# A third early z block, shift products once for both groups, latent values ahead of the first scores, and output products ahead of the last two heads' transposes

## The chip, the core and the metric

The kernel runs on one core of a Trainium2 chip. TensorE (PE) multiplies, VectorE (DVE) and ScalarE (ACT) evict, scale and normalise, GpSimd (POOL) does some element-wise work, and SyncE (SP) issues the DMAs. The metric is the device time of one execution in microseconds (us); the time quoted is the median of three runs.

## What is computed

Two groups of 512 tokens (a prompt and a sample, width 1024) go through the same two-layer trunk. Layer 0 has multi-head latent attention and a two-dimensional neighbourhood attention side by side under a SiLU gate, layer 1 is a bidirectional mLSTM with a SiLU gate `z`. Both layers start with an RMS norm whose scale and shift come from a condition vector.

```python
def trunk(x, c, g_norm, w_ada, b_ada, g_final, even_p, odd_p):
    for l in range(DEPTH):
        mod = jax.nn.silu(c) @ w_ada[l] + b_ada[l]
        shift, scale, gate = jnp.split(mod, 3, axis=-1)
        h = rmsnorm(x, g_norm[l]) * (1 + scale[:, None, :]) + shift[:, None, :]
        ...
        x = x + gate[:, None, :] * out
    return rmsnorm(x, g_final)

def even_mixer(h, w_in0, g_q, g_kv, w_uq, w_ukv, rpb, w_out0):
    q_lat, kv_lat, k_rope, na_q, na_k, na_v, gate = split(h @ w_in0)
    o_mla = mla(q_lat, kv_lat, k_rope, g_q, g_kv, w_uq, w_ukv)   # 8 heads, full softmax
    o_na = neighbourhood_attn(na_q, na_k, na_v, rpb)             # 8 heads, 8 x 16 window
    return (concatenate([o_mla, o_na], axis=-1) * silu(gate)) @ w_out0

def odd_mixer(h, w_in1, conv_w, conv_b, w_q, w_k, w_v, w_gate, b_gate, g_mh, skip, w_out1):
    xm, z = jnp.split(h @ w_in1, 2, axis=-1)                     # 16 + 16 blocks of 128 columns
    xc = silu(centred_conv(xm, conv_w, conv_b))
    ...                                                          # q, k, v, gates, scan both ways
    return ((norm(hs) + skip * xc) * silu(z)) @ w_out1
```

## The kernel before

**Tiling.** Activations lie with features on the 128 partitions and the 512 tokens along the free axis. Every large product runs over blocks of 128 output columns. A block's weights (1024 x 128, 512 KB) come by one DMA into a ring of three slots; `act_split` (ACT, line 523) writes a rounded copy `w_hi` and `dve_split` (DVE, line 535) the remainder `w_lo`, into one of two pairs of buffers. So a block can be split only when the block two before it is done. `three` (lines 553 to 555) issues hi x hi, hi x lo and lo x hi, and a block is 8 such steps, 24 products of 128 x 512. 81 blocks per group are streamed by SP in one order (`stream_weights`, line 548), each issue waiting until the slot's last user was split.

**Order of the work.** The program is written out by hand: for each engine and group the same stages follow one another, the instructions of an engine run in the order in which they are written, and semaphores join the engines. Per group: projections of layer 0 (stage a), latent projections (b), attention (c), output projection of layer 0 and the start of layer 1 (d), then the up-projection (16 blocks `xm`, then the `z` blocks), the scan, and the output projection of layer 1.

**Attention.** `score_pair(j)` (line 1095) makes the scores of one head for half of the queries, DVE takes the maximum (line 1211), ACT the exponential (line 1259), POOL multiplies by the reciprocal sum (line 1274), `turn` (line 1130) transposes on PE, ACT and DVE copy the transposes out (lines 1249 and 1233), and `values_of_two` multiplies by the values. The loop on PE has 28 turns: in turn i it writes scores i, transposes i - 3 and, in odd turns, the values of i - 4. `latent_values(m)` (six products) makes the values of the MLA heads for 128 tokens; it stands behind score pair m for m = 0 to 3, and ACT copies its result out (line 1243) ahead of the exponentials of the same turn. The last two of the 24 transposed tiles have no scores behind them. `out0` (the first block of the output projection) fills in there with three of its eight steps, ahead of the last `values_of_two`.

**Early z.** Layer 1 needs the mean square of the updated `x`, then `rstd`, then `h`. While these are made, PE does two z blocks from `y`, which is `x` times the scale without `rstd`: the product is multiplied by `rstd` afterwards (line 1415), and the shift's part is added as a bias. That bias is a product of the weights with the shift vector, two columns (its rounded part and the remainder, `shl`), made in lines 1308 and 1309 in each of the 16 steps of the two blocks. `dve_h` and `act_h` (lines 580, 585, 591) make `h` in eight parts, with the splits of the first two `xm` blocks in between; `pe_first_two` runs these two blocks interleaved.

**In the xm loop** ACT copies `xm` out of PSUM (line 1398), splits the weights two blocks ahead and applies SiLU to the block before (line 1405); DVE splits (line 535) and runs five taps of the convolution (lines 1422 and 1427). After every second block PE does eight gate products (line 1441). The two early z are stored by SP (line 1481), and only behind these stores does SP issue the weights from the fifth `xm` block on.

## Time and profile before

| what | before |
|---|---|
| median of three runs | 1512.5 us (1511.76 to 1519.93) |
| the profiled execution | 1513.49 us |
| its span, first to last instruction | 1511.7 us |
| mean granted TensorE clock | 0.995 |
| PE busy | 1463.7 us, 97% of the span |
| DVE, ACT, POOL busy | 56%, 45%, 24% |
| DMA | 174.27 MB, mean 115 GB/s |

A row of the timeline gives the start, the time from the first start to the last end of a merged run of instructions, the engine and line, the tiles (out<-in) and the count; in brackets stands how long the engine was idle just before and which instruction ended that. The ends of matmuls are modelled: a 128 x 512 product shows 0.39 us but the next one starts 0.23 us after it, so times on PE are read from start to start. "SPq" is the queue of the engine that issues the DMAs.

### The profile page before, as it was taken

To read this page: it belongs to the slowest core of one execution; us is meant where nothing else is said; L and a number is where in the kernel's file an instruction comes from. 1 tells how busy PE (TensorE), PEld (TensorE's weight loads), DVE (VectorE), ACT (ScalarE), POOL (GpSimd) and SP (SyncE) were. 2 spreads that over 40 slices of the span, in tenths; PEclk is the share of its full clock that TensorE was granted. 3 is DMA by queue.
4 is the path that set the end of the run, shared out by engine and by line. 5 is a ranking of instruction groups with operands and counts; after the bars stand their busy time and mean duration, and the time that the engine had idled before them with its cause. 6 is when DMAs were issued, how large, how long until landed. Compare 5 with 4: busy or idle time off the path is not lost.

```text
span 1511.7 us, 18941 instructions
## 1 busy us (share of the span) xinstructions
PE 1463.7 (97%) x7188; PEld 1117.8 (74%) x7188; DVE 852.8 (56%) x1523; ACT 678.3 (45%) x1170; POOL 355.3 (24%) x448
## 2 busy tenths in 40 slices
PE   8999999999999999999999999999999999999996
PEld 5677765678777787878887886567867778787885
DVE  7523345755885527884443345575588651789423
ACT  3323446645433435543543344674443353555233
POOL 2011023431200023755110002342120002376311
PEclk9999999999999999999999999999999999999999
DMA  9566732224332331116234443221432333111531
GB/s 382 200 214 215 256 117 85 64 56 132 102 94 84 126 104 49 43 48 230 86 127 130 126 125 98 84 57 57 140 98 86 96 113 115 52 42 31 181 97 69
DMA packets 54618, 174.27 MB, mean 115 GB/s; under 512 B 6000, under 2 KB 7408, under 8 KB 52224
## 3 DMA queue, kind: packets, MB, share of 16 engines
q1 hardware_dynamic: 54528, 173.07, 35.7%
q8 instruction: 57, 0.93, 0.3%
q14 instruction: 33, 0.27, 0.1%
HBM read 149.94 MB, written 23.10 MB: 114 GB/s over the span
## 4 chain that ended last, share of the span: by engine, by line
PE 81%; DVE 8%; ACT 5%; DMA 3%; issue 2%; POOL 1%; SPq 0%; DVEq 0%; ACTq 0%; POOLq 0%
PE ps L553 21%; PE ps L554 21%; PE ps L555 21%; PE ps L1095 4%; PE ps L1130 2%; PE ps L1149 2%; PE ps L1618 1%; PE ps L1601 1%; DMA at<-w_ada 1%; DVE w_lo L535 1%; PE ps L302 1%; PE ps L1652 1%; PE ps L1441 1%; PE ps L1112 1%; DMA at<-z_kept 1%
## 5 line engine op out<-in xcount | busy, mean ns | idle before, releaser
L535 DVE TENSOR_TENSOR w_lo<-at,w_hi 128x1024 fp32r<-128x1024 f32 x160 | 199.0, 1244 | 355.2 <-ACT w_hi L523 355.2
L523 ACT ACTIVATE w_hi<-at 128x1024 fp32r<-128x1024 f32 x162 | 169.4, 1046 | 122.6 <-PE ps L555 121.1
L553 PE MATMUL ps<-h_e_hi,w_hi 128*128 128x512 f32 x480 | 190.8, 398 | 7.8 <-DVE w_lo L535 7.8
L555 PE MATMUL ps<-h_e_hi,w_lo 128*128 128x512 f32 x480 | 187.1, 390 | 0.0
L554 PE MATMUL ps<-h_e_lo,w_hi 128*128 128x512 f32 x480 | 186.9, 389 | 0.0
L553 PE MATMUL ps<-h_a_hi,w_hi 128*128 128x512 f32 x384 | 153.6, 400 | 1.8 <-DVE h_a_lo L585 1.0
L554 PE MATMUL ps<-h_a_lo,w_hi 128*128 128x512 f32 x384 | 150.2, 391 | 0.0
L555 PE MATMUL ps<-h_a_hi,w_lo 128*128 128x512 f32 x384 | 150.1, 391 | 0.0
L553 PEld LDWEIGHTS ps<-h_e_hi,w_hi 128*128 128x128 f32 x480 | 90.0, 188 | 43.7 <-DVE at L1427 11.7
L555 PEld LDWEIGHTS ps<-h_e_hi,w_lo 128*128 128x128 f32 x480 | 90.1, 188 | 19.3
L554 PEld LDWEIGHTS ps<-h_e_lo,w_hi 128*128 128x128 f32 x480 | 90.2, 188 | 18.3 <-issue 0.5
L1274 POOL TENSOR_SCALAR at<-at,at 128x256 f32<-128x256 f32 (+1 forms) x128 | 75.6, 606 | 104.9 <-DVE at L1227 104.9
L553 PE MATMUL ps<-u_h_hi,w_hi 128*128 128x512 f32 x256 | 100.2, 391 | 0.0
L555 PE MATMUL ps<-u_h_hi,w_lo 128*128 128x512 f32 x256 | 99.6, 389 | 0.0
L554 PE MATMUL ps<-u_h_lo,w_hi 128*128 128x512 f32 x256 | 99.6, 389 | 0.0
L1427 DVE SCALAR_TENSOR_TENSOR at<-ps,at,at 128x510 f32<-128x510 f32 (+1 forms) x128 | 95.9, 749 | 4.5
L553 PEld LDWEIGHTS ps<-h_a_hi,w_hi 128*128 128x128 f32 x384 | 72.4, 189 | 29.4 <-issue 11.1
L1529 POOL TENSOR_TENSOR at<-at,at 128x512 f32<-128x512 f32 x16 | 22.9, 1452 | 290.0 <-DMA at<-a_rows 290.0
L555 PEld LDWEIGHTS ps<-h_a_hi,w_lo 128*128 128x128 f32 x384 | 72.4, 188 | 15.4
L554 PEld LDWEIGHTS ps<-h_a_lo,w_hi 128*128 128x128 f32 x384 | 72.4, 189 | 14.9 <-issue 0.7
L565 POOL TENSOR_TENSOR at<-at,at 128x512 f32<-128x512 f32 x24 | 37.9, 1581 | 135.4 <-ACT at L1853 92.9
L1095 PE MATMUL ps<-at,at 96*128 96x512 f32 x128 | 62.2, 608 | 5.0 <-DVE at L974 3.8
(289 smaller groups left out, 2972.8 us busy)
## 6 DMA issues: line engine op xcount, KB each, us to landing
at<-blocks_in SPq DMA_DIRECT2D x162, 512.0 KB, 3.7
at<-w_ada SPq DMA_DIRECT2D x32, 512.0 KB, 4.6
at<-w_ada SPq DMA_DIRECT2D x8, 1024.0 KB, 18.1
at<-xs SPq DMA_DIRECT2D x4, 2048.0 KB, 10.5
z_kept<-at SPq DMA_DIRECT2D x32, 256.0 KB, 2.2
at<-z_kept SPq DMA_DIRECT2D x32, 256.0 KB, 2.9
sg_kept<-at SPq DMA_DIRECT2D x16, 256.0 KB, 4.5
at<-sg_kept SPq DMA_DIRECT2D x16, 256.0 KB, 2.7
```

Source lines behind the costliest of these rows:

```text
L523: act.activation(whi[:, n % PAIRS, :, cols], wring[:, n % SLOTS, :, cols], ACT.Copy).then_inc(sem("w_hi"), 1)
L535: dve.tensor_tensor(wlo[:, n % PAIRS], wring[:, n % SLOTS], whi[:, n % PAIRS].bitcast(F32), ALU.subtract)\
L553: pe.matmul(o, stationary[0], moving[0], start=first, stop=False)
L554: pe.matmul(o, stationary[0], moving[1], start=False, stop=False)
L555: return pe.matmul(o, stationary[1], moving[0], start=False, stop=final)
L565: pool.tensor_tensor(acc, acc, sqb[:, c % 2], ALU.add).then_inc(sem("sq_added"), 1)
L1095: last = pe.matmul(ps(s_bank(j) + e), qcat[0:QK, u, m * P:(m + 1) * P], kcat[0:QK, u], start=True, stop=True)
L1130: last = pe.transpose(ps(4 + q)[:, col:col + P], Pt[:, j % 4, m, k * P:(k + 1) * P], ident)
L1149: last = pe.matmul(ps(6 + n % 2)[64 * e:64 * e + 64, 2 * P * half:2 * P * half + 2 * P], vmla[:, s, 2 * n + e], PT[(j - 1 + e) % 4][:, 2 * ...
L1274: last = pool.tensor_scalar(p, p, rinv[:, n:n + 1], 1.0, ALU.mult, ALU.mult)
L1427: dve.scalar_tensor_tensor(y[:, lo:hi], src[:, lo + d:hi + d], vb("convw", t * IC + c), y[:, lo:hi], ALU.mult, ALU.add).then_inc(sem("e_co ...
L1529: pool.tensor_tensor(chunks(Am[d], P), chunks(Abc[:, d], P), mask, ALU.subtract)\
```

## The change

1. `N_ZEARLY = 3`: three z blocks run from `y` instead of two, the third into PSUM bank 3, and the later z loop runs over 13 blocks instead of 14. The marks of the gate work in that loop (`F_PART`, `F_SCAN`, `F_A`, `F_COLS`) move up by one with it. The split of the third early block and of the first two `xm` blocks stand at other places among the parts of `h`. The third early z has no buffer of its own: its normalisation on DVE, its SiLU on ACT and its store stand in turn 1 of the `xm` loop.
2. The shift products run in group 0 only, with four columns (rounded part and remainder for both groups), in the 24 steps of its three early blocks. Group 1 uses the bias kept from group 0.
3. `latent_values(0)` and `(1)` stand ahead of the first score pair, `(2)` and `(3)` behind score pairs 0 and 2. The third goes to bank 5.
4. Two steps of `out0` stand ahead of the transposes of tile 22, and two instead of three ahead of the last values.

```diff
-B_ZEARLY, B_XM, B_Z, B_OUT1 = 33, 35, 49, 65
+N_ZEARLY = 3
+B_ZEARLY, B_XM, B_Z, B_OUT1 = 33, 33 + N_ZEARLY, 49, 65
...
-            act.activation(shl[:, :, 0], mod[:, 1, 0:DC, g], ACT.Copy).then_inc(sem("shl"), 1)
+                act.activation(shl[:, :, 0:G], mod[:, 1, 0:DC, :], ACT.Copy).then_inc(sem("shl"), 1)
...
-        V_BANK = (6, 7, 6, 7)
+        V_BANK = (6, 7, 5, 6)
...
-                if m >= 2:
-                    pe.wait_ge(sem("b_v"), at("b_v", m - 1))
+                if m == 3:
+                    pe.wait_ge(sem("b_v"), at("b_v", 1))
+                elif m < 2:
+                    pe.wait_ge(sem("b_act"), at("b_act", (2, 4)[m]))
...
                     if j == 0:
                         pe.wait_ge(sem("b_kn_act"), at("b_kn_act", 4))
+                        pe.wait_ge(sem("b_v"), at("b_v", 3))
...
+            for m in range(2):
+                latent_values(m)
             for i in range(HALVES + LV):
                 if i < MLA_END:
                     score_pair(i)
-                    if i < TM:
-                        latent_values(i)
+                    if i in (0, 2):
+                        latent_values(2 + i // 2)
                 elif i < HALVES and i % 2 == 0:
                     score_quad(i)
+                if i in (HALVES + LT - 2, HALVES + LV - 1):
+                    for k in (0, 1) if i < HALVES + LT else (2, 3):
+                        out0(pe, 0, k)
                 if LT <= i < HALVES + LT:
                     turn(i - LT)
-                if i == HALVES + LV - 1:
-                    for k in range(3):
-                        out0(pe, 0, k)
                 if i >= LV and i % 2:
                     values_of_two(i - LV)
-            for j, part in ((0, range(3, 7)), (1, range(3)), (0, (7,)), (1, range(3, DC))):
+            for j, part in ((0, range(4, 7)), (1, range(3)), (0, (7,)), (1, range(3, DC))):
...
-            for c in range(2):
+            for c in range(N_ZEARLY):
...
-                    o = ps(Z_BANK + 2)[:, 2 * c:2 * c + 2]
-                    pe.matmul(o, w[0], shl[:, k], start=(k == 0), stop=False)
-                    pe.matmul(o, w[1], shl[:, k], start=False, stop=(k == DC - 1))
-                    last = three(pe, ps(Z_BANK + c), w, (y_E[0][:, k], y_E[1][:, k]), k == 0, k == DC - 1)
+                    if g == 0:
+                        o = ps(BIAS_BANK)[:, 2 * G * c:2 * G * (c + 1)]
+                        pe.matmul(o, w[0], shl[:, k], start=(k == 0), stop=False)
+                        pe.matmul(o, w[1], shl[:, k], start=False, stop=(k == DC - 1))
+                    last = three(pe, ps(Z_BANK[c]), w, (y_E[0][:, k], y_E[1][:, k]), k == 0, k == DC - 1)
...
-            act_h(act, 1, 1, h_E, range(2))
+            act_split(act, B_XM - 1)
+            act_h(act, 1, 1, h_E, range(3))
             act_split(act, B_XM)
-            act_h(act, 1, 1, h_E, range(2, 7))
+            act_h(act, 1, 1, h_E, range(3, 7))
             act_split(act, B_XM + 1)
...
                 act_split(act, B_XM + c + PAIRS)
                 if c >= 1:
                     act_silu(act, c - 1)
+                if c == 1:
+                    early_silu(2)
...
-            dve_h(dve, 1, 1, h_E, xT, {2: B_XM, 7: B_XM + 1})
+            dve_h(dve, 1, 1, h_E, xT, {1: B_XM - 1, 4: B_XM, 7: B_XM + 1})
...
             for c in range(IC):
+                if c == 1:
+                    early_z(2)
...
             stream_weights(sp, B_XM + 2 - SLOTS)
-            for c in range(2):
+            for c in range(N_ZEARLY):
                 sp.wait_ge(sem("z_sg"), at("z_sg", c + 1))
                 sp.dma_start(z_kept[c], sz[:, c % 2]).then_inc(sem(f"z_out{c % 2}"), 16)
             stream_weights(sp, B_Z + 2 - SLOTS)
```

Place 1, PE at the start of attention, before: line 1095 is a score pair (one head, two query tiles), lines 553 to 555 with `ukv_hi` and `ukv_lo` as moving tiles are the latent values.

```order
L1095 MATMUL ps<-at_4096_109,at_4096_108 128x512 x2
L553 MATMUL ps<-ukv_hi,lat_hi 128x512
L554 MATMUL ps<-ukv_lo,lat_hi 128x512
L555 MATMUL ps<-ukv_hi,lat_lo 128x512
L553 MATMUL ps<-ukv_hi,lat_hi 128x512
L554 MATMUL ps<-ukv_lo,lat_hi 128x512
L555 MATMUL ps<-ukv_hi,lat_lo 128x512
L1095 MATMUL ps<-at_4096_109,at_4096_108 128x512 x2
L553 MATMUL ps<-ukv_hi,lat_hi 128x512
```

The same place on PE after (the lines are one to three further down):

```order
L554 MATMUL ps<-ukv_hi,lat_hi 128x512
L555 MATMUL ps<-ukv_lo,lat_hi 128x512
L556 MATMUL ps<-ukv_hi,lat_lo 128x512
L1098 MATMUL ps<-at_4096_109,at_4096_108 128x512 x2
L554 MATMUL ps<-ukv_hi,lat_hi 128x512
L555 MATMUL ps<-ukv_lo,lat_hi 128x512
L556 MATMUL ps<-ukv_hi,lat_lo 128x512
L554 MATMUL ps<-ukv_hi,lat_hi 128x512
L555 MATMUL ps<-ukv_lo,lat_hi 128x512
L556 MATMUL ps<-ukv_hi,lat_lo 128x512
L1098 MATMUL ps<-at_4096_109,at_4096_108 128x512 x4
```

Two latent values now stand wholly ahead of the first score pair, one behind it, and score pairs 1 and 2 follow one another.

Place 2, PE behind the last scores, before: line 1168 is the neighbourhood values of two tiles, line 1130 transposes (eight for each tile, here tiles 21 and 22).

```order
L1168 MATMUL ps<-at_1024_94,at_2048_104 64x8x16
L1168 MATMUL ps<-at_1024_94,at_2048_104 64x8x2x8
L1130 MATMUL ps<-at_1842_49,at_4096_89 128x128 x16
L1168 MATMUL ps<-at_1024_91,at_2048_104 64x8x2x8
L1168 MATMUL ps<-at_1024_91,at_2048_104 64x8x16
```

The same place on PE after; the rows with `o_d` are output products:

```order
L1172 MATMUL ps<-at_1024_94,at_2048_104 64x8x2x8
L1134 MATMUL ps<-at_1842_49,at_4096_89 128x128 x8
L554 MATMUL ps<-o_d,w_hi 128x512
L555 MATMUL ps<-o_d,w_hi 128x512
L556 MATMUL ps<-o_d,w_lo 128x512
L554 MATMUL ps<-o_d,w_hi 128x512
L555 MATMUL ps<-o_d,w_hi 128x512
L556 MATMUL ps<-o_d,w_lo 128x512
L1134 MATMUL ps<-at_1842_49,at_4096_89 128x128 x8
L1172 MATMUL ps<-at_1024_91,at_2048_104 64x8x2x8
```

Six output products now stand between the transposes of tile 21 and those of tile 22.

Place 3, SP's queue from the output projection into the xm loop, before, with what each issue waits for: `blocks_in` are weight blocks, `z_kept` the stores of z, `x_kept` that of `x`.

```order
L548 DMA at_3072_66<-blocks_in 128x1024 [waits w_lo] x8
L1348 DMA x_kept<-at_4096_61 128x4096 [waits x_upd]
L548 DMA at_3072_66<-blocks_in 128x1024 [waits w_lo]
L1481 DMA z_kept<-at_1024_150 128x512 [waits z_sg] x2
L548 DMA at_3072_66<-blocks_in 128x1024 [waits w_lo] x16
```

The same piece of SP's queue after:

```order
L549 DMA at_3072_66<-blocks_in 128x1024 [waits w_lo] x8
L1359 DMA x_kept<-at_4096_61 128x4096 [waits x_upd]
L549 DMA at_3072_66<-blocks_in 128x1024 [waits w_lo] x2
L1507 DMA z_kept<-at_1024_150 128x512 [waits z_sg] x3
L549 DMA at_3072_66<-blocks_in 128x1024 [waits w_lo] x16
```

The sixteen weight blocks, the first of which is the fifth `xm` block as before, now wait behind three stores of z instead of two.

## Rows read from the trace of the kernel before

**Rows 1.** The page: busy time of the engines, and the chain that ended last.

```profile
PE 1463.7 (97%) x7188; PEld 1117.8 (74%) x7188; DVE 852.8 (56%) x1523; ACT 678.3 (45%) x1170; POOL 355.3 (24%) x448
PE 81%; DVE 8%; ACT 5%; DMA 3%; issue 2%; POOL 1%; SPq 0%; DVEq 0%; ACTq 0%; POOLq 0%
```

**Rows 2.** Who PE waited for: us in total, times, longest us.

```profile
PE ps L553 <- DVE w_lo L535: 8.5, 9, 1.3
```

**Rows 3.** Timeline of DVE in the output projection, one row for each block.

```profile
351.94 0.75 DVE L1323 SCALAR_TENSOR_TENSOR at<-ps,at,at 128x512 f32<-128x512 f32 x1 [2.40 <-PE ps L555]
...
357.38 0.75 DVE L1323 SCALAR_TENSOR_TENSOR at<-ps,at,at 128x512 f32<-128x512 f32 x1 [2.40 <-PE ps L555]
```

**Rows 4.** Timeline of PE, group 0, start of attention: score pairs 0 and 2.

```profile
221.45 1.96 PE L1095 MATMUL ps<-at,at 96*128 96x512 f32 x4 [1.49 <-DVE at L974]
...
228.73 1.98 PE L1095 MATMUL ps<-at,at 96*128 96x512 f32 x4 [0.85 <-ACT at L1259]
```

**Rows 5.** Timeline of PE, group 1, the same place.

```profile
937.53 0.39 PE L555 MATMUL ps<-lat_hi,ukv_lo 128*128 128x512 f32 x1
940.24 2.58 PE L1095 MATMUL ps<-at,at 96*128 96x512 f32 x4 [2.33 <-DVE at L974]
...
943.04 0.63 PE L554 MATMUL ps<-ukv_lo,lat_hi 128*128 128x512 f32 x1
943.47 0.63 PE L555 MATMUL ps<-ukv_hi,lat_lo 128*128 128x512 f32 x1
```

**Rows 6.** Timeline of ACT, group 1, ahead of the first exponential.

```profile
941.41 2.44 ACT L942 ACTIVATE at<-ps 64x512 f32<-64x512 f32 x4
...
945.23 0.60 ACT L1243 ACTIVATE at<-ps 128x512 f32<-128x512 f32 x1 [1.15 <-PE ps L555]
```

**Rows 7.** Busy time by stretch; the eighth figure, after POOL's, is PE's granted clock.

```profile
940.00:945.00 5.00, 4.76 (x10) 2.92 (x11) 2.70 (x4) 3.91 (x8) 0.00 (x0) 0.66 0.33 104
```

**Rows 8.** Timeline of PE, group 0, tail of attention.

```profile
307.59 1.06 PE L1130 MATMUL ps<-at,at 128*128 128x128 f32 x8 [1.36 <-ACT at L1249]
...
311.37 0.48 PE L553 MATMUL ps<-o_d,w_hi 128*128 128x512 f32 x1
...
313.62 2.01 PE L1168 MATMUL ps<-at,at 128*64 128x128 f32 x24
```

**Rows 9.** Timeline of PE, group 0, early z and the first three xm blocks.

```profile
357.18 0.17 PE L1308 MATMUL ps<-shl,w_hi 128*128 128x2 f32 x1
...
358.10 0.16 PE L1308 MATMUL ps<-shl,w_hi 128*128 128x2 f32 x1
...
373.63 0.39 PE L553 MATMUL ps<-h_e_hi,w_hi 128*128 128x512 f32 x1
...
379.39 0.50 PE L553 MATMUL ps<-h_e_hi,w_hi 128*128 128x512 f32 x1 [1.32 <-DVE w_lo L535]
...
387.76 0.47 PE L553 MATMUL ps<-h_e_hi,w_hi 128*128 128x512 f32 x1 [1.26 <-DVE w_lo L535]
```

**Rows 10.** Timeline of DVE, group 0: first part of h, reduction behind its last, splits.

```profile
365.54 1.42 DVE L580 SCALAR_TENSOR_TENSOR at<-at,at,at 128x512 f32<-128x512 f32 x2 [3.92 <-ACT at L1386]
...
381.46 0.15 DVE L1412 TENSOR_REDUCE at<-ps 128x2 f32<-128x4 f32 x1
...
386.39 1.23 DVE L535 TENSOR_TENSOR w_lo<-at,w_hi 128x1024 fp32r<-128x1024 f32 x1 [3.58 <-ACT w_hi L523]
...
391.33 1.22 DVE L535 TENSOR_TENSOR w_lo<-at,w_hi 128x1024 fp32r<-128x1024 f32 x1
```

**Rows 11.** Timeline of ACT, group 0: SiLU of the early z and the next split.

```profile
382.30 1.28 ACT L1395 ACT_TABLE_LOAD   x1 [1.53 <-DVE at L1415]
...
385.31 1.05 ACT L523 ACTIVATE w_hi<-at 128x1024 fp32r<-128x1024 f32 x1
```

**Rows 12.** Weight blocks issued from 360 to 400 us: time from issue to landing.

```profile
DMA to landing us min/median/max: 3.5/4.1/5.0
```

**Rows 13.** The page, DMA issues: KB each, median us to landing.

```profile
at<-w_ada SPq DMA_DIRECT2D x8, 1024.0 KB, 18.1
```

More of the change, by code:

```diff
@@ L131, in trunk @@
     bif = take(2)
-    shl = take_r("shl", 2 * DC).rearrange("p (k s) -> p k s", s=2)
-    zb = take(2)
+    shl = take_r("shl", 2 * G * DC).rearrange("p (k s) -> p k s", s=2 * G)
+    zb = take(N_ZEARLY * G)
     Gt = chunks(take(IC * P), P)
@@ L1295, in d_tensor @@
         def d_tensor(pe):
-            for c in range(2):
+            for c in range(N_ZEARLY):
                 b = B_ZEARLY + c
                 wait_split(pe, b)
-                pe.wait_ge(sem("x_upd"), at("x_upd", 5 + c))
-                if c == 0:
+                pe.wait_ge(sem("x_upd"), at("x_upd", 5 + Z_BANK[c]))
+                if c == 0 and g == 0:
                     pe.wait_ge(sem("x_upd"), at("x_upd", 7))
@@ L1393, in act_up @@
             for c in range(2):
-                act.wait_ge(sem("z_norm"), at("z_norm", c + 1))
-                act.activation(sz[:, c], sz[:, c], ACT.Silu, bias=zb[:, c:c + 1]).then_inc(sem("z_sg"), 1)
+                early_silu(c)
             for c in range(IC):
@@ L1482, in e_sync @@
             stream_weights(sp, B_Z + 2 - SLOTS)
-            for c in range(2, IC):
+            for c in range(N_ZEARLY, IC):
                 stream_weights(sp, min(B_Z + c + 2, B_OUT1) - SLOTS)
@@ L1692, in e_tensor @@
             pe_up(pe)
-            for c in range(2, IC):
+            for c in range(N_ZEARLY, IC):
                 z_block(c)
-                if c == 3:
+                if c == F_PART - 1:
                     pe_gates(pe, IC - 2)
-                if c == 4:
+                if c == F_PART:
                     pe_gate_sum(pe)
@@ L1777, in e_scalar @@
             act_up(act)
-            for c in range(2, IC):
-                if c == 2:
+            for c in range(N_ZEARLY, IC):
+                if c == N_ZEARLY:
                     act_silu(act, IC - 1)
-                if c == 4:
+                if c == F_PART:
                     act.wait_ge(sem("f_pe"), at("f_pe", 1))
@@ L1786, in e_scalar @@
                     act.wait_ge(sem(f"z_out{c % 2}"), at(f"z_out{c % 2}", 16 * (c // 2)))
[L1787 removed]
+                act.activation(sz[:, c % 2], up_bank(IC + c - N_ZEARLY), ACT.Silu).then_inc(sem("z_sg"), 1)
                 if c < IC - 1:
                     act_split(act, B_Z + c + PAIRS)
[L1790 removed]
+                if c == F_PART + 1:
                     act.wait_ge(sem("f_row"), at("f_row", 1))
@@ L1969, in e_vector @@
             dve_up(dve)
-            for c in range(2, IC):
-                if c == 5:
+            for c in range(N_ZEARLY, IC):
+                if c == F_PART + 1:
                     gate_rows()
```

51 lines of the change are left out of this document (31 added, 20 removed).

## The prediction

> **What bounds the kernel now.** I read the page first: PE is busy for 97% of the span and carries 81% of the chain that ended last [rows 1]. So the time is PE's work plus PE's waits, and an edit is worth what it takes from either; DVE, ACT and POOL count only where PE waits for them. Then I read who PE waited for (its longest entry, nine waits for split weights, is only 8.5 us [rows 2]) and the timeline of PE at the places that the diff touches, from start to start. The unit is one block of 24 products, 5.44 us, as the distance of two evictions in the output projection shows [rows 3]: 0.227 us a product, 0.68 a step of three. Last I followed the engine that ends each wait. All of it is for one execution of 1513.49 us (span 1511.7, 1.8 around it), 1.0 above the median of 1512.5; I take the sum off the median.
>
> **Part 1, shift products.** In the early z blocks a step with its two shift products begins 0.92 us after the step before it [rows 9], without them 0.68: a pair costs 0.24. Before, each group has 16 steps, 32 pairs in all; after, group 0 has 24 and group 1 none. That is 1.9 us more in group 0, 3.8 less in group 1, **-1.9 in all**. Four columns instead of two I take at the same price: the first of a pair is followed by a product of another weight tile, and its 0.17 us is far shorter than a 512-column product's 0.39 [rows 9]. A rule speaks against this price. The row shows 0.12 us for each tiny product; the Trainium skill (TensorE: Matmul & The Clock Gate, Back-to-back issue gap) gives 1 to 64 columns about 60 cycles, some 25 ns, and as an estimate from it the sixteen products saved would be 0.4 us, the sum 1.5 less. The same page (LDWEIGHTS) prices a weight load by its columns, 107 ns for 128, which is what the row agrees with: here every product loads its own weights.
>
> **Part 2, the third early z.** It moves 24 products forward, so its work costs nothing by itself. What it buys is time for h. Before, the two xm blocks behind the early z take from 373.63 to 387.76, 14.1 us for 10.9 us of work: 3.25 us lost, nearly all in two waits of 1.32 and 1.26 for split weights [rows 9]. What is late next?
>
> Group 0: the third block ends at 373.6 + 5.44 + 8 x 0.24 = 381.0, two xm blocks end at 391.9. DVE's parts of h ran from 365.5 to 381.5 with two splits [rows 10]; a third split (1.2) and its waits bring their end to about 386, well ahead of the last steps that need them. But the third xm block's split cannot start until the first xm block is done, four steps before the second ends, at 389.2 plus some 0.25 of tail; a copy (0.5), then from the split on ACT to the product 2.45 (385.31 to 387.76 [rows 9, 11]) give 392.4. PE waits 0.45. Gain 2.8.
>
> Group 1 has no shift products, so its three blocks take 18.05 us where two took 16.45: PE arrives only 1.6 us later, at 386.1 with both xm blocks done (times of group 0). The parts of h start 1.0 earlier (four pairs fewer ahead of the mean square), and with the third split end at about 381.0. Behind them stand the normalisations, a table load, two SiLU, a copy and the split: 6.3 us from 381.46 to 387.76 [rows 9 to 11], so 387.2: PE waits 1.1. Gain 2.15. Together **-4.95**; bounds 3.2 (each wait as long as one of before) to 6.5 (none).
>
> **Part 3, SP's queue.** The third store of z waits for an SiLU that now stands in turn 1 of the xm loop, and the weights of the fifth xm block are queued behind it; before, they were issued behind the second. In times of before: the first convolution ends at 391.33 [rows 10], normalisation on DVE 0.65, two SiLU on ACT 0.65 each in its wake, a store's issue 0.4: the load goes out at 393.1 instead of 385.3. It lands 4.1 us later (3.5 to 5.0 [rows 12]), at 397.2. ACT, in order, stands at this split: 1.05 for it, 0.7 for the SiLU of block 1 behind it, 398.9. The gate products of PE behind the fourth xm block need that SiLU; the block ends at 387.76 + 10.88 = 398.64. PE waits 0.3, at the ends of the landing 0 or 1.2. The normalisation also sits ahead of DVE's next split, which PE needs at 393.2: 391.33 + 0.65 + 1.2 = 393.2, so 0.1 more. **+0.8 in both groups** (0 to 2.6). DVE needs 4.94 us a block there [rows 10], below PE's 5.44, and catches up.
>
> **Part 4, latent values first.** Group 0: PE stood idle for 1.49 us ahead of the first scores and 0.85 ahead of score pair 2 [rows 4]. Three of four latent values now run ahead of the latter. But score pair 2 waits for the first exponential, which ACT starts only behind its copies of the keys and a table load, not behind PE; I leave it at 228.73. What goes is the six products of the third latent value from behind it: 6 x 0.227 = 1.36; the new idle time ahead of score pair 2 is about 1.8 us. Group 1: there ACT also waited 1.15 us for the first latent value, having ended its keys at 943.87, with a shift copy of 0.2 in between [rows 6]. Both go, so the first exponential is 1.36 earlier: 2.7 in all. **-4.1.** Score pair 1 now waits on ACT's first two key copies, at 942.65 in group 1 (half of 2.44 [rows 6]), and gets there later.
>
> **Part 5, output products at the tail.** The transposes of tile 22 waited 1.36 us for ACT's copy of tile 21, behind the last exponentials [rows 8]. Two steps of the output block, six products, 1.36 us, fill it: their weights and inputs are long ready, and they delay nothing on ACT. Nine products there took 2.25 us ahead of the last values [rows 8]; six will take 1.6, and three fewer follow. **-1.36 in each group, -2.7.** If ACT's copy came earlier too, nothing would be hidden; if the last gated tile is late by what the values start earlier, half: bounds 1.3 and 2.7. I take 2.7, the row being the wait itself.
>
> Sum: -1.9 - 4.95 + 0.8 - 4.1 - 2.7 = -12.85. 1512.5 - 12.85 gives **1499.7 us**. In the later z loop the gate work keeps its distance to the start of the loop, the decay rows lose one block of slack; I cost that at nothing.
>
> **Rivals.** (a) *PE's clock falls in the new idle time.* In group 1 the wait of 2.33 us ahead of the scores was followed by a granted clock of 0.66 over 5 us [rows 5, 7], with products 0.43 apart, the lower level, 1.2 GHz; behind waits of 1.49 and 1.36 no such rows follow [rows 4, 8]. The Trainium skill (TensorE: Matmul & The Clock Gate, What's actually happening) calls the throttled state the default that activity releases, which agrees. The new idle times ahead of score pair 2 are 1.8 and 2.2 us, between these. About eight products and pairs at half rate cost some 1.6 us, now in front of nothing that hides them: 1501.3 with one group, 1502.9 with both. (b) *The weight load is later than rows 12 say*: each us beyond 3.8 goes straight to PE in both groups; at twice the share 1503 to 1507. (c) *Slower than before*: the same load, queued with the store of z and the next block, at 11 us and more: 4.1 + (12.85 + 0.8) / 2 = 10.9 is where it decides. The nearest row that far is a 1024 KB load at 18.1 [rows 13], which would give 1527; no 512 KB row comes near. (d) *The moved latent values buy nothing*, since score pair 2 waits for ACT either way and the exponentials become the bound: 1503.8. Against it, PE shows no wait between pair 3 and the neighbourhood heads. (e) *Tiny products at the page's 25 ns*: 1501.2; the row speaks against it.
>
> **Numbers.** Forecast 0.60; (a) 0.17, (b) 0.09, (c) 0.03, (d) 0.06, (e) 0.02; 0.03 that several gains fail at once and it ends within 0.5% (7.6 us, about what a measurement of this kernel can tell from no change), near 1508. Range 1497.0 (no wait left in part 2, no cost in part 3) to 1505.0 (a in both groups with part 3 at its upper end). Faster by over 0.5% means below 1504.9: all of the forecast, (a), (d), (e) and a third of (b), 0.88; same (the rest of (b) and the several at once) 0.09; slower (c) 0.03.
>
> **What would show it.** Right: no idle time ahead of line 1098's first row and about 2 us ahead of its third pair; no wait at the transposes of tile 22; both xm waits for split weights gone but one short one ahead of the third xm block; 48 rows of tiny products in group 0 and none in group 1; the fifth xm block's load issued some 8 us later against the third block's start. Wrong: a clock below 1 behind score pair 2, a wait of PE for the gates or for the fifth xm block of over 1.5 us, or new waits late in the z loop where the decay rows have lost their slack.

## The result

| | before | after |
|---|---|---|
| median of 20 executions each | 1518.16 us (1510.34 to 1522.26) | 1503.12 us (1498.16 to 1510.73) |
| ratio, 95% interval | | 0.9923 (0.9906 to 0.9941) |
| the profiled execution, its span | 1513.49, 1511.7 | 1508.36, 1506.5 |
| mean granted TensorE clock in it | 0.995 | 0.988 |

The kernel is faster, by 0.6 to 0.9%. The executions of both kernels stand in two groups, called the lower and the upper one below: before, nine at 1510.3 to 1513.3 us and eleven at 1518.0 to 1522.3; after, eleven at 1498.2 to 1504.0 (mean granted clock 0.994 and more) and nine at 1505.7 to 1510.7 (0.987 to 0.989). The clock of the twenty of before is not on record; in 65 others of that kernel 0.990 or less goes with 1517.6 us and more. Medians of the lower groups are 1512.5 and 1499.9, 12.6 apart; of the upper ones 1519.9 and 1509.2, 10.7 apart. The profile of before is one of the lower group, that of after one of the upper. A second profile of the changed kernel, taken beside the experiments, is one of the lower group: 1499.57 us, span 1497.8. Stages are compared with this one, since only profiles of the same group can be compared.

The page of the second profile, busy time and chain (as [rows 1]):

```profile
PE 1459.2 (97%) x7172; PEld 1115.5 (74%) x7172; DVE 852.4 (57%) x1523; ACT 679.6 (45%) x1169; POOL 357.1 (24%) x448
PE 83%; DVE 8%; ACT 4%; DMA 2%; issue 2%; POOL 1%; SPq 0%; DVEq 0%; ACTq 0%; POOLq 0%
```

Who PE waited for in it (us in total, times, longest; as [rows 2]):

```profile
PE ps L554 <- DVE w_lo L536: 4.6, 7, 1.0
PE ps L1134 <- ACT at L1258: 2.7, 8, 0.3
PE ps L1098 <- ACT at L1268: 2.7, 2, 1.5
```

Still PE from end to end. The waits for split weights fell from 8.5 to 4.6 us.

Timeline of PE in the same profile (start, time, line, tiles, count, idle time before), at the places of [rows 4, 8, 9], group 0, and of the third xm block in group 1:

```profile
222.27 1.88 PE L1098 MATMUL ps<-at,at 96*128 96x512 f32 x4
...
228.50 1.98 PE L1098 MATMUL ps<-at,at 96*128 96x512 f32 x4 [1.25 <-ACT at L1268]
...
303.57 1.09 PE L1134 MATMUL ps<-at,at 128*128 128x128 f32 x8
304.41 0.48 PE L554 MATMUL ps<-o_d,w_hi 128*128 128x512 f32 x1
...
306.02 1.06 PE L1134 MATMUL ps<-at,at 128*128 128x128 f32 x8
...
354.35 0.17 PE L1318 MATMUL ps<-shl,w_hi 128*128 128x4 f32 x1
...
355.27 0.17 PE L1318 MATMUL ps<-shl,w_hi 128*128 128x4 f32 x1
...
389.40 0.47 PE L554 MATMUL ps<-h_e_hi,w_hi 128*128 128x512 f32 x1 [0.27 <-DVE w_lo L536]
...
1099.11 0.47 PE L554 MATMUL ps<-h_e_hi,w_hi 128*128 128x512 f32 x1 [0.99 <-DVE w_lo L536]
```

The idle time ahead of the first scores is gone (222.27), that ahead of score pair 2 is 1.25 instead of 0.85. The transposes at 306.02 stand behind six output products without the wait of 1.36. Four columns cost what two did, 0.92 us a step. Of the two waits of 1.3 in each group one is left, 0.27 and 0.99 long.

The same in stages, from PE's starts in the two profiles of the lower group; "forecast" is the working of the prediction, taken apart by stage:

| stage | before | after | difference | forecast |
|---|---|---|---|---|
| group 0: stage a to score pair 2 | 189.94 | 189.63 | -0.31 | 0 |
| to the first transposes of the neighbourhood heads | 52.40 | 51.03 | -1.37 | -1.36 |
| to the first early z | 76.05 | 74.82 | -1.23 | -1.36 |
| to the third xm block (one z block more) | 30.58 | 35.05 | +4.47 | +4.56 |
| to the first key product behind the z loop (one z block fewer) | 188.96 | 183.65 | -5.31 | -5.04 |
| to stage a of group 1 | 203.05 | 202.95 | -0.10 | 0 |
| group 1: to score pair 2 | 168.87 | 167.12 | -1.75 | -1.36 |
| to the first transposes of the neighbourhood heads | 52.43 | 51.03 | -1.40 | -1.36 |
| to the first early z | 76.05 | 74.84 | -1.21 | -1.36 |
| to the third xm block | 30.59 | 30.12 | -0.47 | -0.55 |
| to the first key product | 188.94 | 183.59 | -5.35 | -5.04 |
| to the last product | 202.96 | 202.45 | -0.51 | 0 |
| before stage a and behind the last product | 50.88 | 51.52 | +0.64 | 0 |
| sum | 1511.7 | 1497.8 | -13.9 | -12.9 |

Where the change does nothing, two profiles of one group differ by up to 0.6 us in a stage. Two things stay open so far: the clock of group 1 behind score pair 2, which in the upper profile fell as one rival had it, and the 8 us between the groups.

### The profile page after: what moved, and what is told of

It reads as the page before. It is cut to its first block, busy times and chain, and to the rows that moved or that the text cites. A ratio compares the mean times of both kernels' runs of the same rounds, so it can differ in the third digit from the quotient of the medians.

```text
span 1506.5 us, 18911 instructions
## 1 busy us (share of the span) xinstructions
PE 1470.7 (98%) x7172; PEld 1121.4 (74%) x7172; DVE 851.2 (57%) x1523; ACT 679.0 (45%) x1169; POOL 357.8 (24%) x448
## 4 chain that ended last, share of the span: by engine, by line
PE 85%; DVE 7%; ACT 4%; issue 2%; DMA 1%; POOL 1%; SPq 0%; DVEq 0%; ACTq 0%; POOLq 0%
PE ps L554 22%; PE ps L556 21%; PE ps L555 21%; PE ps L1098 3%; PE ps L1134 2%; PE ps L1153 2%; PE ps L303 2%; PE ps L1644 1%; PE ps L1627 1%; DVE w_lo L536 1%; PE ps L1678 1%; PE ps L1467 1%; PE ps L1172 1%; PE ps L1115 1%; PE ps L1697 1%
## 5 line engine op out<-in xcount | busy, mean ns | idle before, releaser
L554 PE MATMUL ps<-h_e_hi,w_hi 128*128 128x512 f32 x464 | 184.5, 398 | 3.9 <-DVE w_lo L536 3.9
L556 PE MATMUL ps<-h_e_hi,w_lo 128*128 128x512 f32 x464 | 181.0, 390 | 0.0
L555 PE MATMUL ps<-h_e_lo,w_hi 128*128 128x512 f32 x464 | 180.8, 390 | 0.0
```

The source lines that it names most:

```text
L554: pe.matmul(o, stationary[0], moving[0], start=first, stop=False)
L555: pe.matmul(o, stationary[0], moving[1], start=False, stop=False)
L556: return pe.matmul(o, stationary[1], moving[0], start=False, stop=final)
```

## Experiments

All are the changed kernel with one edit unless it says otherwise; stages are measured as above.

### The clock behind score pair 2 of group 1

In the first profile of the changed kernel, PE at score pair 2 of group 1, and then busy time by stretch (the eighth figure is the granted clock, as in [rows 7]):

```profile
946.66 1.88 PE L1098 MATMUL ps<-at,at 96*128 96x512 f32 x4
950.28 3.55 PE L1098 MATMUL ps<-at,at 96*128 96x512 f32 x4 [1.74 <-ACT at L1268]
952.85 1.34 PE L554 MATMUL ps<-ukv_hi,lat_hi 128*128 128x512 f32 x1
954.02 0.40 PE L555 MATMUL ps<-ukv_lo,lat_hi 128*128 128x512 f32 x1
```

```profile
949.00:954.00 5.00, 3.72 (x5) 1.64 (x6) 1.09 (x3) 3.54 (x10) 1.36 (x2) 0.66 0.00 0
```

Score pair 3 starts at 955.18, 4.90 us behind pair 2, in group 0 3.21: 1.69 us lost. The first experiment fills the idle time with products, in group 1 alone:

```diff
+                if i == 2 and g == 1:
+                    pe.wait_ge(sem("b_kn_act"), at("b_kn_act", 4))
+                    for _ in range(7):
+                        pe.matmul(ps(4), ukv_r[0][:, 0, 512:640], lat_r[0][:, 2], start=True, stop=True)
```

> The changed kernel with seven more products (results never read) on PE in group 1, in the idle time ahead of score pair 2. In the changed kernel PE is idle there for 1.74 us, pair 2 then takes 2.57 us to the next product where group 0 takes 1.42, and pair 3 starts 4.90 us behind pair 2 where group 0 needs 3.21. Theory: the 1.69 us are PE's lower clock after the idle time. Then with PE busy there pair 2 starts within 0.2 us of its old place, pair 3 follows 3.2 us behind it, the granted clock of these 5 us is 1.00 instead of 0.66, and everything behind it in group 1 starts some 1.6 us earlier: 1498.2 us against 1499.9 with an undisturbed first stage. Rival: the delay is that of ACT and DVE at the start of the exponentials and only shows on PE; then pair 3 stays 4.9 us behind and the time stays at 1499.9, or 0.2 above.

The same two views of this run:

```profile
940.37 2.17 PE L1183 MATMUL ps<-lat_hi,ukv_hi 128*128 128x512 f32 x7
942.70 1.98 PE L1098 MATMUL ps<-at,at 96*128 96x512 f32 x4 [0.16 <-ACT at L1272]
944.12 0.80 PE L554 MATMUL ps<-ukv_hi,lat_hi 128*128 128x512 f32 x1
...
945.91 1.88 PE L1098 MATMUL ps<-at,at 96*128 96x512 f32 x4
```

```profile
941.00:946.00 5.00, 4.84 (x18) 3.03 (x17) 2.64 (x4) 3.97 (x12) 1.36 (x2) 1.00 0.00 0
```

Pair 2 comes 3.64 us behind pair 1 as before (3.62), pair 3 again 3.21 behind it, the clock is 1.00. The delay was PE's clock, not ACT or DVE: PE waits for nobody between pairs 2 and 3, and the three distances within pair 2 are 0.79 to 0.85 us at the lower clock, 0.43 to 0.53 in the second profile. That filling the place removes it, this one profile does not show, because the fall is not in every execution. Eight profiles have this place unfilled: behind idle times of 1.39, 1.46, 1.48, 1.53 and 1.75 us pair 3 follows after 3.2 us, behind 1.74, 1.80 and 1.84 the clock fell. Eight have it filled (this one, and seven with all latent values ahead of pair 2, as in the next experiment, with at most 0.41 us of idle time): none fell. In group 0, with 1.08 to 1.32, there is no fall either. The time was 1500.61 (1498.72 to 1501.97, four executions, all of the lower group), no less than the changed kernel's lower group of 1499.9; the kernel before, timed beside it, stood at 1513.9 in its lower group, 1.4 above the 1512.5 of the result.

### All latent values ahead of score pair 2

```diff
-        V_BANK = (6, 7, 5, 6)
+        V_BANK = (6, 7, 5, 4)
...
-                    if i in (0, 2):
-                        latent_values(2 + i // 2)
+                    if i < 2:
+                        latent_values(2 + i)
```

ACT copies the fourth behind the third, ahead of the third exponential.

> The changed kernel with the last latent value, too, ahead of score pair 2 (in bank 4, its copy on ACT behind that of the third). Theory: pair 2 waits for the first exponential either way, so the six products (1.36 us) fill the idle time of 1.16 us in group 0 and 1.74 in group 1. Group 0: pair 2 0.2 later, 1.16 gained. Group 1: 0.38 us of idle time left, 1.36 gained, and with so short an idle time the clock stays up, 1.69 more. Sum -4.2: 1495.7 against 1499.9 with an undisturbed first stage. Rival 1, the exponentials bound the start: the transposes of the first tile, 1.36 earlier, wait for POOL's first normalised tile, and PE gets back under 0.5 us in group 0. Rival 2, the clock of group 1 falls whatever stands there: -2.5 in all, 1497.4.

1500.22 us (four executions, 1496.65 to 1507.04; the three of the lower group have a median of 1498.4). From the first score pair to the first output product attention took 81.31 us in group 0 and 81.63 in group 1, where the second profile of the changed kernel has 82.14 and 82.38: 0.8 each instead of the 1.16 and 1.36 expected, and no fall. Rival 1 holds in part: a new wait of 0.19 stands ahead of score pair 4, for the third exponential (PE, group 0):

```profile
227.78 3.81 PE L1098 MATMUL ps<-at,at 96*128 96x512 f32 x8
231.42 1.04 PE L1134 MATMUL ps<-at,at 128*128 128x128 f32 x8
232.65 1.95 PE L1098 MATMUL ps<-at,at 96*128 96x512 f32 x4 [0.19 <-ACT at L1268]
```

### Parts 1 and 2, each without the other

```diff
-N_ZEARLY = 3
+N_ZEARLY = 2
```

with the splits and the third block's normalisation and SiLU put back as before.

> The changed kernel with two early z blocks instead of three, all other parts kept: the shift products once for both groups stand without the third block. Theory: parts 1 and 2 work together. In group 1 PE arrives at the first xm block 3.84 us earlier than in the kernel before (16 pairs of 0.24 us), and since h and the split weights come only about 1.0 earlier, it waits for them: of 3.84 some 1.0 is gained, where the two parts together gained 5.83. Group 0 is as in the kernel before, 0.87 worse than the change. Sum against the changed kernel +5.7: 1505.6 where that has 1499.9. Rival, the parts add up: part 1 keeps its 3.84 in group 1 and the missing third block costs only what it gained beside shift products, 0.87 in group 0 and 5.83 - 3.84 = 2.0 in group 1: 1502.8.

From the first output product to the first key product group 0 took 269.45 us instead of 268.64 (second profile), group 1 268.39 instead of 263.64: +0.8 and +4.75, 5.6 in all (theory 5.7). The median of the lower group is 1507.35, 1.75 above the theory's 1505.6; the kernel before, timed beside it, stood 1.4 higher, as above. PE in group 1, its waits in the first three xm blocks:

```profile
1093.58 0.50 PE L554 MATMUL ps<-h_e_hi,w_hi 128*128 128x512 f32 x1 [0.40 <-DVE h_e_lo L586]
1095.03 0.50 PE L554 MATMUL ps<-h_e_hi,w_hi 128*128 128x512 f32 x1 [0.49 <-DVE h_e_lo L586]
...
1100.23 0.50 PE L554 MATMUL ps<-h_e_hi,w_hi 128*128 128x512 f32 x1 [1.32 <-DVE w_lo L536]
...
1108.52 0.47 PE L554 MATMUL ps<-h_e_hi,w_hi 128*128 128x512 f32 x1 [1.20 <-DVE w_lo L536]
```

Without the third block PE arrives before h: the products removed become waits. The other half, shift products in both groups:

```diff
-                if c == 0 and g == 0:
+                if c == 0:
...
-                    if g == 0:
+                    if True:
```

> The changed kernel with the 48 shift products made in group 1, too, where nothing reads them. Theory: 24 pairs of 0.24 us are 5.76 us more ahead of the first xm block of group 1; the wait ahead of its third xm block shrinks from 0.98 to the 0.27 that group 0 shows: +5.05, 1505.0 where the changed kernel has 1499.9. Rival: tiny products are cheaper where no reader waits for their bank; at half the price +2.2, 1502.1. By the Trainium skill (TensorE: Matmul & The Clock Gate, Back-to-back issue gap) with some 25 ns for each of them it would be an estimated 1.2 us in all and +0.5.

1506.44 us (five executions; lower group 1506.0). Group 1 took 269.54 us over the same stretch, +5.90, forecast +5.05. The first early z to the first xm block took 23.73 instead of 18.09: 5.64 for 24 pairs, 0.235 a pair. The wait ahead of the third xm block fell to 0.27 as expected; 0.9 more came from elsewhere, as the timeline shows of ACT and then of PE at the gate products behind the fourth xm block:

```profile
1114.54 1.06 ACT L524 ACTIVATE w_hi<-at 128x1024 fp32r<-128x1024 f32 x1 [4.07 <-DMA at<-blocks_in]
1115.50 0.70 ACT L1422 ACTIVATE at<-at,at 128x512 f32<-128x512 f32 x1
...
1116.26 1.06 PE L1467 MATMUL ps<-at,at 128*32 128x512 f32 x8 [0.90 <-ACT at L1422]
```

That is the chain of part 3 and of rival (b): the fifth xm block's weights, issued at 1109.56 behind the third store of z, were split 4.98 us later, ACT stood there, and PE waited for the SiLU behind it. In the second profile of the changed kernel the same load was split 3.84 us after its issue (394.82 to 398.66 in group 0), and PE did not wait. Put ahead of the store:

```diff
             for c in range(N_ZEARLY):
+                if c == 2:
+                    stream_weights(sp, B_XM + 3 - SLOTS)
```

> The changed kernel with the weights of the fifth xm block issued ahead of the third store of z. Theory: the load, issued at 402.13 us in group 0 of the changed kernel and split 3.95 us later, goes out some 9 us earlier, ACT no longer waits 3.04 us for it, and the gate products behind the fourth block find their SiLU done. On PE that is worth about 0.1 us in each group, and up to 0.9 where the landing takes 5 us as in the run with shift products in both groups. Rival: the third store, now behind that load, frees its buffer later, and the sixth block's load behind it is late: PE waits at the fifth or sixth xm block for 0.5 us or more.

ACT at the split of the fifth xm block's weights, group 0, in the first profile of the changed kernel and then in this run:

```profile
406.08 1.06 ACT L524 ACTIVATE w_hi<-at 128x1024 fp32r<-128x1024 f32 x1 [3.04 <-DMA at<-blocks_in]
```

```profile
402.72 1.05 ACT L524 ACTIVATE w_hi<-at 128x1024 fp32r<-128x1024 f32 x1
```

The load went out at 393.71 us, in the first profile of the changed kernel at 402.13; ACT no longer waited there, and neither did PE. From the third xm block to the same product in the z loop PE took 106.70 and 106.69 us in the two groups, with the store first 106.73 and 106.69, before the change 106.63 and 106.62: part 3 cost 0.1 us a group, and at most 0.03 of it was the queue. The sixth block's load was not late: no wait, against the rival. One execution, 1508.45 us, upper group.

### The tail undone

```diff
-                if i in (HALVES + LT - 2, HALVES + LV - 1):
-                    for k in (0, 1) if i < HALVES + LT else (2, 3):
-                        out0(pe, 0, k)
```

and three steps ahead of the last values again.

> The changed kernel with its last part undone: three steps of the output block ahead of the last values, none ahead of the transposes of tile 22. Theory: the wait of 1.36 us for ACT's copy of tile 21 comes back in both groups, ahead of the transposes of tile 22, and the first output block ends 1.36 us later, measured from the third score pair on. Rival: part of it was never gained, since the copy comes earlier now, with the rest of attention; then the wait is well below 1.36.

PE at the transposes of tiles 21 and 22, group 0:

```profile
312.89 1.08 PE L1134 MATMUL ps<-at,at 128*128 128x128 f32 x8
315.34 1.07 PE L1134 MATMUL ps<-at,at 128*128 128x128 f32 x8 [1.36 <-ACT at L1258]
```

The wait is back, to the hundredth, in both groups. From score pair 3 to the first early z it took 123.9 us in both groups instead of 122.6 and 122.7: 1.2 a group. One execution, 1511.13, upper group.

### The two groups: the first stage

The second profile and the first differ ahead of stage a, where the diff changes nothing. The first stage folds small matrices and multiplies the condition by its weights (two weight columns at a time), with fillers at the start. Busy time by stretch, second profile, then first:

```profile
15.00:20.00 5.00, 4.66 (x38) 2.67 (x37) 5.00 (x13) 2.30 (x5) 4.42 (x5) 1.00 1.00 419
20.00:25.00 5.00, 3.79 (x34) 2.37 (x34) 5.00 (x15) 2.84 (x4) 3.65 (x3) 1.00 1.02 428
```

```profile
15.00:20.00 5.00, 5.00 (x25) 3.23 (x24) 5.00 (x15) 2.24 (x4) 4.42 (x5) 0.53 1.01 424
30.00:35.00 5.00, 5.00 (x22) 2.61 (x19) 1.19 (x6) 0.00 (x0) 0.00 (x0) 0.50 1.01 404
35.00:40.00 5.00, 5.00 (x34) 2.97 (x36) 0.60 (x4) 2.97 (x4) 0.00 (x0) 0.92 0.70 286
```

At the lower level, 1.2 GHz, from 15 to 36 us, PE did 25 instead of 38 instructions in a stretch, and its first product of stage a came at 46.40 instead of 38.87. These 7.5 us are most of the 8.8 between the two executions, and everything behind is moved by them; 1.7 more are the clock of group 1, and the other stages differ by up to 0.5, some the other way. Two kernels changed the fillers: the first as shown, with one more product ahead of stage a, the second by leaving them out (`busy(0)`).

```diff
-        busy(2)
+        busy(6)
```

> The changed kernel with four more filler products (six instead of two, line 377) while PE waits for the first weights of the condition, and one more behind the last fold, ahead of stage a; nothing reads them. In profiles so far the first product of stage a starts at 38.8 to 39.2 us, or at 46.4 and 48.5 where the granted clock stood at 0.50 from some 15 to 35 us; of 77 executions of the kernels so far 33 show the low mean clock of 0.990 or less that goes with this and 6 to 9 us more. Theory: the idle time of 0.4 to 1.4 us ahead of the first of these products is what lets the clock fall later. Then with PE busy there at most 1 in 10 executions shows the low mean clock. Rival: the fall does not depend on what PE does there; then some 4 in 10 show it. The product ahead of stage a fills the idle time of 0.99 us there, behind which products stood 0.43 us apart for 1.3 to 4 us; if that is the cause, stage a is 1 us shorter to its first thirty products; else 0.3 us longer.

> The changed kernel without the two filler products of line 377 behind the first transposes: PE idles from about 4.9 to 8.9 us. Theory: idle time there lets the clock fall some 6 us later; with four us of it nearly every execution has the first product of stage a at 46 us or later and a mean clock of 0.990 or less, 1507 to 1511 us. Rival: the fall does not depend on it, and some 4 in 10 executions show it, as in the kernels so far.

Neither came out as told. With six fillers all twelve executions had the low mean clock, 1513.18 us in the median; the first product of stage a came at 51.46, and the clock fell at 16 to 17 us, among the folds:

```profile
15.00:20.00 5.00, 3.24 (x20) 3.06 (x19) 5.00 (x13) 2.43 (x4) 4.54 (x4) 0.69 1.02 433
```

PE was idle for 1.03 us there, ahead of the fifth fold; in the first profile of the changed kernel it was not, so this fall can come from the idle time as well as from the kind of product. The product ahead of stage a gains next to nothing: in the two profiles that have it the clock does not fall there, in 14 of the other 15 it does, but sixty products later PE is 15.4 us behind the start of stage a with it, and 15.4 to 15.7 without it (changed kernel and its variants). With no fillers all ten had a mean clock of 0.994 to 0.996 and were still as slow, 1516.25: there PE never came up. Its products stand at half rate from 8.44 to 43 us, in stretches whose granted clock reads 1.00. What both have in common is where the rate rises, at the four full products of lines 645 and 647, which are all products of 128 weight columns by 512 (kernel without fillers; compare the eight products of line 303 ahead of them and behind):

```profile
38.47 1.89 PE L303 MATMUL ps<-at,at 128*2 128x512 f32 x8
40.29 2.07 PE L645 MATMUL ps<-at,at 128*128 128x512 f32 x2
42.16 1.91 PE L647 MATMUL ps<-at,at 128*128 128x512 f32 x2
...
44.22 0.27 PE L368 MATMUL ps<-at,at 128*128 128x128 f32 x1
...
45.00 1.04 PE L303 MATMUL ps<-at,at 128*2 128x512 f32 x8
```

All nine profiles with a low first stage rise within these products or 0.1 us behind them. Eight of them had fallen between 13 and 18 us (an expectation below says 14 to 17); the ninth, without fillers, had never been up. The kernel that joined the fillers with the two edits above:

> The changed kernel with all four latent values ahead of score pair 2, the weights of the fifth xm block ahead of the third store of z, six filler products at the start and one ahead of stage a. Theory by stages: attention 0.7 us shorter in group 0 and 0.8 to 2.7 in group 1 (the latter where the clock had fallen), 0.1 to 0.9 from the load, about 1 from stage a: 1496.5 us with an undisturbed first stage, and if the fillers keep the clock up, a median of 1496.5, 6 to 7 below the 1503.1 of the changed kernel. Rival: the fillers change nothing; then the executions stand in two groups, near 1497.5 and 1506, as those of the changed kernel do near 1500 and 1509.

1510.44 us, all twelve executions with the low mean clock, stage a at 55.09: the rival is wrong as well, the fillers made it worse. Then three kernels side by side: the changed kernel, the two edits without fillers, and these with full products put between the light ones (each call shows as two products in a trace):

```diff
             for c in range(folded, FOLDS[k]):
                 fold(c)
+                if c in (3, 6, 7, 8):
+                    pe.matmul(ps(4), ident, ada_w[k][:, 0:T], start=True, stop=True)
```

> The changed kernel again, beside the next ones. Theory: its executions and those of the kernel before stand in two groups each, by the clock of the first 40 us, which the change does not touch; so 1500 and 1509 us here, 1512.5 and 1520 before, some 12 us apart within a group, and the clock of group 1 behind score pair 2 falls only where PE was idle for 1.74 us or more (in three of the six runs so far with that idle time between 1.39 and 1.84). Rival: the change itself makes the low first stage more or less frequent; then the shares of the two groups differ clearly from those before (34 of 63 executions so far against 17 of 44 for the changed kernel and those with the same first stage).

> The changed kernel with all four latent values ahead of score pair 2 and the weights of the fifth xm block ahead of the third store of z, without any filler. Theory: attention 0.7 us shorter in group 0 and 0.8 to 2.7 in group 1, the load worth under 0.1: 1498 and 1507 us in the two groups, 1.5 to 3.4 below the changed kernel in the same group. Rival: the gain is eaten later, by waits for the exponentials; then no difference.

> The kernel before this one in the call (all latent values early, load ahead of the store) with four more 128 x 512 products in the first stage, behind the folds 3, 6, 7 and 8; nothing reads them. Six fillers at the start made every execution fall to the low clock at about 16.5 us, none at all kept PE at half rate from the start to 43 us. Theory: it is the light work of the first stage (products of two weight columns, 16-column products) behind which the clock falls; with four full products between them it stays up, no execution shows a mean clock of 0.990 or less, and they cost at most 4 x 1.0 us where PE had no slack: one group at 1499 to 1502. Rival: the fall does not depend on it: two groups, as without them, each up to 4 us later.

| kernel | executions | median | lower group | upper group |
|---|---|---|---|---|
| changed kernel | 6 | 1504.22 | 3: 1499.57 to 1501.60 | 3: 1506.84 to 1510.73 |
| both edits | 6 | 1500.82 | 3: 1496.56 to 1497.39 | 3: 1504.25 to 1505.09 |
| with four full products | 6 | 1498.78 | 4: 1497.19 to 1498.86 | 2: 1504.07, 1504.64 (clock 0.992) |

Between the medians of three the two edits are worth 3.9 us in the lower group and 5.0 in the upper, more than the 1.5 to 3.4 expected; with three executions in each, up to 3.9 us apart, the surplus is not settled. With one full product among the first folds and three behind, two executions still fell; by their mean clock and time they stayed low for less long. The last kernels part the two places: behind folds 1, 3 and 5, between 10 and 16 us, or behind folds 6, 7 and 8.

> All latent values early and the load ahead of the store, with three 128 x 512 products among the first six folds (behind folds 1, 3 and 5, between some 10 and 16 us), which nothing reads. In every profile in which the granted clock stood at 0.50 in the first stage it fell between 14 and 17 us, among these folds, and rose within the four full products of lines 645 and 647. Theory: the light products of these folds let it fall, so full products among them prevent it: no execution with a mean clock of 0.992 or less, all near 1497 to 1499.5 (each product costs up to 1 us where nothing hides it). Rival: what happens there does not decide it; about half of the executions are in the upper group, near 1505 to 1507.

> As the kernel before it, but the three full products stand behind folds 6, 7 and 8, from some 18 us on. Theory: the clock falls at 14 to 17 us as often as without them (about half of the executions), but rises behind these products instead of at 36 us: an upper group with a mean clock of 0.992 and some 6 us above the lower one instead of 8. Rival: it falls as seldom as with the products among the folds, or stays low until 36 us all the same.

> All latent values early and the load ahead of the store, without any filler, again beside the two kernels before it. Theory: two groups, 1497 and 1505 us, with about half of the executions in each, as in its first run.

| kernel | executions | median | mean clock of the slower ones |
|---|---|---|---|
| products among the first folds | 6 | 1499.22 (1497.30 to 1501.36) | none: 0.996 and more |
| products behind them | 6 | 1498.09 (1497.41 to 1502.96) | 2 with 0.993, 1502.03 and 1502.96 |
| none | 6 | 1498.06 (1497.13 to 1506.56) | 2 with 0.989, 1504.93 and 1506.56 |

The counts go as the theory had it: with full products among the light ones nothing falls; with them behind, some executions fall but lose 5 us instead of 8. No profile caught a fall with either, so that the clock rises sooner there is read off the mean clock (0.993 for 0.989) and not seen. Six executions each are few: at five in twelve for the kernel with none (both runs), six without a fall have a chance of some 4%. The products cost about 1.7 us (stage a at 40.54 instead of 38.87). That they pay is not shown: the mean is 1499.2 against 1500.6 for the twelve without, a difference of 1.4 with a standard error of 1.3. The kernels of this table's first and last row take 0.9887 (0.9863 to 0.9911) and 0.9895 (0.9865 to 0.9925) of the time of the kernel before, where the changed one takes 0.9923 (0.9906 to 0.9941): the intervals overlap.

## Why the prediction was wrong, and what in it was right

**The base** is the step that failed. "I take the sum off the median" of three executions, 1512.5: but the three ran from 1511.76 to 1519.93, and the prediction never asked where the 8.2 us came from. They were the two groups, and of the 20 executions eleven stood in the upper: the median of before is 1518.16, 5.7 above the base. 1499.7 is a forecast of the changed kernel's lower group, and holds there (1499.9); its median over both, 1503.12, is 3.4 above, and its upper group, 1505.7 to 1510.7, lies wholly outside the range of 1497 to 1505. The range held terms for every step of the change and none for the kernel's own spread, which the table of times showed: that term stood at nothing without a reason. The runs put 7.4 us (before) and 9.3 (after) between the medians of the groups; between the two profiles of the changed kernel 7.5 of 8.8 are the clock of the first stage. Of the kernel before no upper execution was profiled; that its groups have the same cause is read off its mean clock. That 1503.12 lies in the range at all is luck: it stands between the two slowest of the eleven lower executions, 1502.27 and 1503.96, and with two more in the upper group it would have been above 1505.

**The mechanism and the sum** were right within the lower group. Between profiles of one group the change took 13.9 us, between the medians of the lower groups 12.6; forecast 12.85. Each stage that the change touches stands within 0.4 us of its forecast. In the table, parts 1 and 2 together brought 6.9 (forecast 6.85) beside the 0.2 that part 3 cost, part 4 4.8 (4.1) with the 0.31 ahead of score pair 2, part 5 2.4 (2.7). Parts 1, 2, 3 and 5 were each undone in a run; part 4 was not, and its size is read from the stages.

**Rival (a)** came true in part. In the first profile the clock of group 1 fell behind the new idle time of 1.74 us (expected 2.2) and cost 1.69 us (expected 1.6), so that the latent values brought 1.2 there instead of 2.7. In the second, behind 1.46 us, it did not, and they brought 3.15. It is neither the rule nor absent: three of eight profiles with the place unfilled, none of eight with it filled. The forecast idle time of about 1.8 us in group 0 has no working; rows 4 give 1.49 + 0.85 - 1.36 = 0.98, and 1.08 to 1.32 were measured.

**Part 1**: 0.235 us a pair, forecast 0.24, by the run with shift products in both groups. The Trainium skill's figure (TensorE: Matmul & The Clock Gate, Back-to-back issue gap), rival (e), does not fit: each product took 0.12 us here. **Part 2**: the remaining waits were 0.27 and 0.99 (forecast 0.45 and 1.1). Its lower bound of 3.2, with each wait as long as one of before, comes to (3.25 - 1.3) x 2 = 3.9. That the two parts only work together was in the working, not said: together they brought 6.7 us (the four stages from the first early z to the key products, with what part 3 cost), and apart, by the runs without the other, 1.1 (6.7 less 5.6) and 0.8 (6.7 less 5.9, the late load included).

**Part 3** is the term of the sum that was mis-sized: +0.4 a group forecast, 0.1 measured. The landing was as told (3.84 against 4.1), but in the second profile the SiLU ended at 400.34 us, when the fourth block's 10.88 us from 389.40 were just over. The bound of 1.2 is real: 0.90 at 4.98 us.

**Part 4** in group 0: -1.37 for -1.36 behind score pair 2, and 0.31 ahead of it, where nothing was forecast and profiles differ by as much. **Part 5**: the tables give 1.21 and 1.23 for 1.36, the undone tail the wait of 1.36 itself.

## What to carry to other kernels

Ask what the spread of the times shown is before taking a median for a base, and price it like any other term; compare two profiles only after their first stages agree. Products removed ahead of a wait buy nothing until something else fills the wait: cost such edits together. Where a stretch of light products sometimes runs at the lower clock, a few full ones among them may keep it up (six of six executions here), at their own cost; more of them at the start made every execution fall.

## What was not expected of the hardware

The first stage falls to 1.2 GHz in about half of the executions, in 26 of 63 with the changed kernel and those with the same first stage, in 49 of 85 with the kernel before; whether the change has a part in that difference, the runs do not settle. Nor do they show what decides it from one execution to the next. The Trainium skill (TensorE: Matmul & The Clock Gate, What's actually happening) says that the monitor behind the clock runs free of the kernel, so that the same kernel starts differently from run to run; that would fit, and no run here shows it. In the kernel without fillers products stood at half rate for 35 us while the granted clock read 1.00; with six fillers the first of them stand 0.85 us apart up to 6.56 us and 0.43 from 7.05 on, at a reading of 1.00 throughout. So the reading says nothing until the first change, and the distance of the products is to be read beside it.
